# ScalarE's tanh-form GELU function in place of a GELU built from square, product, tanh and product

### What does this kernel compute?

```python
def conv_ffn(h, w_up, conv_w, conv_b, w_down):          # first block, D_FF = 2816
    up = h @ w_up
    up = causal_depthwise_conv(up, conv_w) + conv_b     # 3 taps
    gate, val = jnp.split(up, 2, axis=-1)
    return (jax.nn.gelu(gate) * val) @ w_down           # gelu: the tanh form

def hybrid_mixer(xn, ...):                              # second block
    proj = jnp.einsum('bsd,de->bse', xn, w_in)
    ...
    u = jax.nn.gelu(u_g)
    vg = rms_norm_2(jax.nn.gelu(v_g), g_gmlp_v)
    mix = spatial_product(w_spatial * tri, vg) + b_spatial
    gated = u * mix
    y_g = head_rms(gated) * g_gmlp_out
    ...
```

### What was edited?

The GELU of the FFN and of the second mixer becomes one activation function of ScalarE. The two multiplications around the tanh on VectorE go, with their waits; the result is the GELU itself and not its double, so the factor 0.5 goes and the epsilon of the two norms behind it is scaled to match. The GELU of the first block's state-space branch keeps its old form. All other lines stand in the order they had.

```diff
@@ FFN, ScalarE @@
                 act.wait_ge(conv_g, j + 1)
-                act.activation(fs[:, b, 0], acc[:, b, 0], ACT.Square).then_inc(gelu_sq, 1)
+                act.activation(fs[:, b, 0], acc[:, b, 0], ACT.Gelu_apprx_tanh).then_inc(gelu_th, 1)
                 weights_high(max(UNIT_AT[("fv", j)] + 2 + SPLIT_RING, HIGHS.get(j, (0, 0))[1]))
                 if j == 3:
                     later_params()
...
-                act.wait_ge(gelu_in, j + 2)
-                act.activation(fs[:, b, 0], fs[:, b, 0], ACT.Tanh, scale=GELU_K * GELU_C).then_inc(gelu_th, 1)
@@ second mixer, ScalarE @@
             for i in range(TT):
-                act.mul(gv[:, i], pb.bank(("vg", i))[:], rstd[:, i:i + 1])
-                act.activation(gvs[:, i], pb.bank(("vg", i))[:], ACT.Square, scale=rstd[:, i:i + 1]
+                act.activation(gv[:, i], pb.bank(("vg", i))[:], ACT.Gelu_apprx_tanh, scale=rstd[:, i:i + 1]
                                ).then_inc(p_freed["act"], 1)
             weights_high(UNIT_AT["o2", 1] + 1)
...
-            for i in range(TT):
-                gelu_tanh(FT + 1 + i, gvs[:, i])
             act.wait_ge(if_ready, 1)
             link(act.activation(ifr[:, 2], ifr[:, 1], ACT.Abs))
             link(act.activation(ifr[:, 2], ifr[:, 2], ACT.Exp, scale=-1.0))
             act.activation(ifr[:, 2], ifr[:, 2], ACT.Ln, bias=1.0).then_inc(if_ln, 1)
             for i in range(TT):
-                act.wait_ge(vb_ready, i + 1)
+                act.wait_ge(*pb.read(("vg", i)))
                 act.activation(gvs[:, i], gv[:, i], ACT.Square, accum_out=vsum[:, i:i + 1]).then_inc(vsq, 1)
...
             def evict_ug(i):
                 act.wait_ge(used, UNIT_AT["ug", 2 * i + 1] + 1)
-                act.copy(two(ug, i), pb.bank(("ug", i))[:])
-                act.activation(two(ugs, i), pb.bank(("ug", i))[:], ACT.Square).then_inc(p_freed["act"], 1)
+                act.activation(two(ug, i), pb.bank(("ug", i))[:], ACT.Gelu_apprx_tanh).then_inc(p_freed["act"], 1)
...
             weights_high(UNIT_AT["qk2", 1] + 1)
-            gelu_tanh(FT + 3, two(ugs, 0))
             evict_ug(1)
             act.wait_ge(gt_done, 1)
...
             weights_high(UNIT_AT["qk2", 5] + 1)
-            gelu_tanh(FT + 4, two(ugs, 1))
             evict_o(0)
             decayed(0)
@@ FFN, VectorE @@
                 ins.then_inc(conv_g, 1)
                 low_of(LOWS[j][1])
+                low_of(LOWS[j][2])
                 dve.wait_ge(conv_g, j + 1)
-                dve.wait_ge(gelu_sq, j + 2)
-                stt(fs[:, b, 0], fs[:, b, 0], 1.0 / GELU_C, acc[:, b, 0], ALU.add, ALU.mult).then_inc(gelu_in, 1)
-                low_of(LOWS[j][2])
                 dve.wait_ge(gelu_th, j + 2)
-                link(stt(fs[:, b, 1], fs[:, b, 0], 1.0, acc[:, b, 0], ALU.add, ALU.mult))
                 if j >= 3:
                     dve.wait_ge(used, UNIT_AT[("dn", j - 3)] + 1)
-                link(stt(hid32[:, b], fs[:, b, 1], 0.5, acc[:, b, 1], ALU.mult, ALU.mult))
+                link(tt_(hid32[:, b], fs[:, b, 0], acc[:, b, 1], ALU.mult))
@@ second mixer, VectorE @@
-            for i in range(TT):
-                dve.wait_ge(*pb.read(("vg", i)))
-                gelu_inner(gv[:, i], gvs[:, i])
...
-            for i in range(TT):
-                gelu_twice(FT + 1 + i, gv[:, i], gvs[:, i]).then_inc(vb_ready, 1)
...
             weights_low("qk2", 0)
-            dve.wait_ge(*pb.read(("ug", 0)))
-            gelu_inner(two(ug, 0), two(ugs, 0))
             weights_low("qk2", 1)
-            gelu_twice(FT + 3, two(ug, 0), two(ugs, 0))
             weights_low("qk2", 4)
...
             decay_in(0)
-            dve.wait_ge(*pb.read(("ug", 1)))
-            gelu_inner(two(ug, 1), two(ugs, 1))
             decay_in(1)
-            gelu_twice(FT + 4, two(ug, 1), two(ugs, 1))
```

More of the change, by code:

```diff
@@ L913, in _ @@
             for i in range(TT):
-                act.mul(gv[:, i], pb.bank(("vg", i))[:], rstd[:, i:i + 1])
-                act.activation(gvs[:, i], pb.bank(("vg", i))[:], ACT.Square, scale=rstd[:, i:i + 1]
+                act.activation(gv[:, i], pb.bank(("vg", i))[:], ACT.Gelu_apprx_tanh, scale=rstd[:, i:i + 1]
                                ).then_inc(p_freed["act"], 1)
             weights_high(UNIT_AT["o2", 1] + 1)
-            def gelu_tanh(g, scratch):
-                act.wait_ge(gelu_in, g + 1)
-                act.activation(scratch, scratch, ACT.Tanh, scale=GELU_K * GELU_C).then_inc(gelu_th, 1)
-            for i in range(TT):
-                gelu_tanh(FT + 1 + i, gvs[:, i])
             act.wait_ge(if_ready, 1)
@@ L1615, in _ @@
                 dve.wait_ge(vsq, i + 1)
-            link(ts(ms[:, 0:TT], vsum, -0.5 / 512, ALU.mult, -2.0 * EPS, ALU.add))
+            link(ts(ms[:, 0:TT], vsum, -0.5 / 512, ALU.mult, -0.5 * EPS, ALU.add))
             link(rsqrt(TT))
@@ L1696, in _ @@
             dve.wait_ge(*xb.read(("mix", 1)))
+            dve.wait_ge(*pb.read(("ug", 1)))
             tt_(gm, gm, ug, ALU.mult).then_inc(gm_ready, 1)
@@ L1717, in of_branch @@
             def of_branch(bank, o):
-                return ts(o, bank[:, 0:16], -0.5 / 64, ALU.mult, -2.0 * EPS, ALU.add)
+                return ts(o, bank[:, 0:16], -0.5 / 64, ALU.mult, -0.5 * EPS, ALU.add)
             def of_heads(first_head):
```

### What does the profiler show before the change?

The page is one execution under the profiler, slowest core; times in us unless marked ns, Lnnn a source line. Parts: engine busy times, 40 slices in busy tenths (PEclk is TensorE's granted clock), DMA queues, the critical chain, the costliest instruction groups (busy, mean ns, idle before and its releaser), DMA issues.

```text
span 1129.9 us, 17641 instructions
## 1 busy us (share of the span) xinstructions
PE 1087.6 (96%) x6992; PEld 792.8 (70%) x6992; DVE 648.0 (57%) x1312; ACT 395.9 (35%) x662; POOL 6.0 (1%) x21
## 2 busy tenths in 40 slices
PE   9989999999999899998999989999999999999995
PEld 5978778987899899998799984444444444444442
DVE  4999996756468999988899752222222222222213
ACT  5512326446364565555675321111111111111112
POOL 2000000000000000000000000000000000000000
PEclk9999999999999999999999989999999999999998
DMA  7544323544245667774533598999999999999994
GB/s 293 170 149 137 106 91 111 172 168 131 75 150 183 210 225 240 247 262 166 181 130 125 203 387 344 421 420 421 419 420 420 421 421 421 421 420 421 420 421 170
DMA packets 56835, 302.61 MB, mean 268 GB/s; under 512 B 6576, under 2 KB 7472, under 8 KB 32176
## 3 DMA queue, kind: packets, MB, share of 16 engines
q1 hardware_dynamic: 53568, 287.60, 66.1%
q10 hardware_dynamic: 3184, 13.87, 3.4%
HBM read 300.39 MB, written 1.05 MB: 267 GB/s over the span
## 4 chain that ended last, share of the span: by engine, by line
PE 76%; DVE 11%; DMA 8%; ACT 2%; issue 2%; ACTq 0%; SPq 0%; DVEq 0%
PE psum L1961 75%; DVE arena L1114 3%; DVE w_low L1114 3%; DMA arena<-in_experts 2%; DMA spare<-in_experts 2%; DMA sq<-in_experts 2%; DVE arena L1117 2%; ACT w_high L634 1%; DVE rt L1117 0%; PE psum L2630 0%; DVE h_low L1114 0%; DMA arena<-in_memT 0%; ACT arena L873 0%; DVE sq L1114 0%; DVE h L1117 0%
## 5 line engine op out<-in xcount | busy, mean ns | idle before, releaser
L1961 PE MATMUL psum<-arena 128*64 128x512 f32 (+5 forms) x1448 | 259.3, 451 | 8.2 <-DMA arena<-in_experts 2.5
L1961 PEld LDWEIGHTS psum<-arena 128*64 128x64 f32 (+2 forms) x1448 | 135.5, 162 | 133.0 <-issue 118.3
L1114 DVE TENSOR_TENSOR w_low<-ring,w_high 128x1024 fp32r<-128x1024 f32 x146 | 176.9, 1220 | 21.5 <-ACT w_high L634 21.0
L634 ACT CAST w_high<-ring 128x1024 fp32r<-128x1024 f32 x146 | 151.1, 1044 | 30.9 <-DMA ring<-in_stream 21.3
L1961 PE MATMUL psum<-h_high,w_high 128*128 128x256 f32 x528 | 151.2, 286 | 4.0 <-DVE w_low L1114 2.5
L1961 PE MATMUL psum<-h_low,w_high 128*128 128x256 f32 x528 | 148.2, 281 | 0.0
L1961 PE MATMUL psum<-h_high,w_low 128*128 128x256 f32 x528 | 148.1, 281 | 0.0
L1961 PE MATMUL psum<-y_high,w_high 128*128 128x256 f32 x480 | 135.8, 283 | 4.1 <-DVE w_low L1114 3.1
L1117 DVE SCALAR_TENSOR_TENSOR arena<-arena,psum 128x512 f32<-128x512 f32 x40 | 27.5, 687 | 192.1 <-ACT arena L1049 185.8
L1961 PE MATMUL psum<-y_low,w_high 128*128 128x256 f32 x480 | 134.4, 280 | 0.0
L1961 PE MATMUL psum<-y_high,w_low 128*128 128x256 f32 x480 | 134.4, 280 | 0.0
(11 more groups left out here) (260 smaller groups left out, 1441.1 us busy)
## 6 DMA issues: line engine op xcount, KB each, us to landing
ring<-in_stream SPq DMA_DIRECT2D x180, 512.0 KB, 3.5
arena<-in_experts SPq DMA_DIRECT2D x85, 1024.0 KB, 26.2
parts<-in_experts SPq DMA_DIRECT2D x27, 1024.0 KB, 26.4
ring<-in_experts SPq DMA_DIRECT2D x27, 1024.0 KB, 26.1
spare<-in_experts SPq DMA_DIRECT2D x16, 1024.0 KB, 26.8
x<-in_experts SPq DMA_DIRECT2D x9, 1024.0 KB, 25.7
arena<-in_experts ACTq DMA_DIRECT2D x8, 1024.0 KB, 7.0
sq<-in_experts SPq DMA_DIRECT2D x8, 1024.0 KB, 26.5
```

The costliest lines, as they stand in the source:

```text
L634: act.copy(wh[:, high_slot(m)], ring[:, n_ % RING]).then_inc(hi_ready, 1)
L1114: return dve.tensor_tensor(o, a, b, op)
L1961: return pe.matmul(o, a, b, start=start, stop=stop, skip_group_check=True)
```

### What were the times without the change?

| what | value |
|---|---|
| median of 3 runs | 1130.48 us (1128.76 to 1131.59) |
| profiled execution: time, span | 1131.74 us, 1129.9 us |
| granted TensorE clock, mean | 0.994 |
| TensorE busy | 1087.6 us (96%) |
| VectorE busy | 648.0 us (57%) |
| ScalarE busy | 395.9 us (35%) |
| chain of work that ended last | PE 76%, DVE 11%, DMA 8%, ACT 2%, issue 2% |

### What was expected?

TensorE was taken to bound the kernel up to about 665 us, then the experts' stream at 420 GB/s. From 1130.5 us, less 4.8 at the FFN's two ends, plus 0.2 in the mixer: 1125.9 us, range 1122.0 to 1130.0.

### Did it help?

About level: a run takes 0.41% less time than it did.

The changed kernel takes 1126.6 us (median of 7 runs, 1125.7 to 1128.29) beside 1131.02 us for the kernel before (7 runs, 1128.76 to 1134.52). The ratio is 0.9959, 95% interval 0.9947 to 0.9972: about 4.4 us faster.

What follows compares the result with a forecast made beforehand.

Steps and rivals of the forecast that it cites:

- That the middle is worth nothing: FFN from 380 to 500 us: TensorE busy 119.98 of 120 us, so the change is worth nothing there.
- The start: 3.5 us booked: FFN's start, 360 to 380 us: 3.5 of TensorE's 4.23 us idle time taken back.
- The failed step: FFN's start: first three steps save about 0.85, 0.85 and 1.3 us on VectorE, covering most of the first stall.
- The end: 1.3 us booked: FFN's end, 510 to 527 us: 1.3 of TensorE's 1.37 us idle time taken back.
- The mixer: 0.2 us lost booked: Second mixer: no gain, and 0.2 us lost to added table loads on ScalarE, which has slack there.
- the stall of 1.08 us behind the mixer's GELUs that the prediction left standing: Second mixer, 585 to 587 us: TensorE's stall hangs on a weight cast behind a copy that stays; nothing booked.
- The count of loads: Second mixer: GELU alternating with Exp and Ln gives about four more table loads, 1283 ns each, if tables aren't shared.
- The strongest way to the other side: Loads delay weight casts, all four cost 1.28 us, FFN's start stays ring-bound: 1134.3 us; slower by over 0.3%: chance 0.08.
- That the experts' stream shifts with its start: Behind about 665 us: experts' loads, streamed at 420 GB/s and released by used experts, shift with the stream's start.

### Why was the prediction right about the sum, and where its steps missed?

The prediction was 1125.9 us, made of a gain of 3.5 us at the FFN's start, 1.3 us at its end, nothing in between, and a loss of 0.2 us in the mixer. Measured were 1126.6 us. The sum came out near by luck, as a term that was too large by 1.4 us and one that was too small by 0.9 nearly cancel; that the change pays at the FFN's two ends and nowhere else was foreseen.

**The cause.** The gain of 4.4 us is the shrinking of TensorE's stalls at the two ends of the FFN, where it waits for operands that VectorE makes: by the starts of the same matmuls in both traces, 2.11 us over the first steps and 2.18 us over the last. With the FFN's part of the change alone the kernel took 1126.87 us beside 1133.86 us for the kernel before (ratio 0.9941, 0.9923 to 0.9959), and the two gains were 2.12 and 2.19 us; of the rest of those 7 us some 1.3 go with the granted clock (the runs of the kernel before at 0.991 to 0.994, as in these runs, have a median of 1132.6 us) and 1.4 stay open. With the mixer's part alone it took 1132.4 us beside the same 1133.86 (ratio 0.9991, 0.9971 to 1.0011), and the gains were -0.11 and 0.02 us.

**That the middle is worth nothing: right.** TensorE is busy 119.98 of the 120 us from 380 to 500 us before and all 120 after, and its lead after the change (how much earlier the same matmul starts), 1.12 us, doesn't change from step 5 to the last down products. With the old GELU put back in 14 of the 22 steps the kernel took 1127.66 us (ratio 0.9949, 0.9930 to 0.9967). Some 12 us of saved VectorE work (14 steps with two operations of 422 ns) had no price.

**The start: 3.5 us booked, 2.1 measured.** The failed step is the one that said the first three steps save about 0.85, 0.85 and 1.3 us on VectorE and that this covers most of the stall (4.24 us idle from 360 to 380 us by that window's row, not 4.23). The operations went, but VectorE came to wait where it had worked. From a step's first tap to the operation behind the split of its result VectorE took 5.96, 5.94 and 4.86 us in steps 0 to 2 before, and 6.80, 5.48 and 3.49 after: step 0 got longer by 0.84 us, step 1 gave 0.46 and only step 2 the 1.37 that was booked for it. When TensorE started again behind the stall that follows step 2 (370.22 before, 370.26 after) it had gained 0.95 us. The other 1.16 us came with step 3, which the prediction did not book: VectorE had waited 1.54 us there for a tanh that stood in ScalarE's order behind the issuing of six small transfers (372.27 to 375.84 us), the GELU stands ahead of them, and TensorE's stalls before 379.80 and 382.93 went whole. VectorE's timeline in the kernel after, steps 0 and 1:

```profile
351.22 1.22 DVE L1102 TENSOR_TENSOR w_low<-ring,w_high 128x1024 fp32r<-128x1024 f32 x1
354.05 1.23 DVE L1102 TENSOR_TENSOR w_low<-ring,w_high 128x1024 fp32r<-128x1024 f32 x1 [1.61 <-ACT w_high L634]
...
360.66 1.23 DVE L1102 TENSOR_TENSOR w_low<-ring,w_high 128x1024 fp32r<-128x1024 f32 x1 [0.29 <-ACT w_high L634]
```

In these two steps of the kernel before VectorE does not wait for a high part at all; now it does for 1.90 us. The larger one is the table load of the first GELU, which the prediction did not count (it counted loads in the mixer only), ahead of the high part of the weights; ScalarE's timeline of the same run:

```profile
351.36 1.28 ACT L885 ACT_TABLE_LOAD   x1
352.65 0.42 ACT L885 ACTIVATE arena<-arena 128x256 f32<-128x256 f32 x1
352.98 1.04 ACT L634 CAST w_high<-ring 128x1024 fp32r<-128x1024 f32 x1
```

So TensorE waits 0.90 us for the operand of the first down product, where its timeline before shows no idle time. Yet the load alone is not the answer: with it moved ahead of the FFN's steps, by one GELU of a single column, the gain at the start was 2.37 and 2.76 us in two traces, against 1.99 with a tanh there that moves no load, because VectorE then waited up to 0.85 us for weights on their way through the ring. The time did not move (1126.66 us beside 1126.33 with the tanh). The work saved on one engine was spent on waiting for the engine that feeds it, and for the loads that feed that one.

**The end: 1.3 us booked, 2.18 measured.** The step took the stall from the busy time of TensorE (1.37 us idle from 510 to 527 us). By the starts of the matmuls, which otherwise follow each other at 0.117 us, the same stalls before the change are larger: 0.98 us before the matmul at 519.19, 0.17 at 522.32 and 0.70 at 525.95, and 0.10 to 0.11 us more behind the first matmul of each. That sums to 2.17 us, and all of it went: after the change no such gap is left between 514.27 us and the norm. A matmul's end is modelled and lasts 0.28 us in the records where the next one starts after 0.117, so a busy sum fills the edges of each stall, and swallowed the one at 522.32 whole. The Trainium skill has this in "Perfetto Trace Analysis", Identifying the Most-Contended Engine: the busy share of matmuls is not a good measure of how close TensorE is to its peak, and the share of its peak FLOP rate and the weight loads' busy share are to be used instead. The trace agrees: the weight loads' idle time in these three places is 1.98 us, nearer to 2.17 than the 1.37. The start's stall, too, is larger by the starts: 5.8 us from 354 to 385 us before, of which 3.8 are left.

**The mixer: 0.2 us lost booked, 0.14 us gained.** TensorE's lead grew from 2.54 to 2.68 us there, and the stall of 1.08 us behind the mixer's GELUs that the prediction left standing is there as before. The count of loads was right, four more than before in the mixer at 1283 ns each, and so was it that ScalarE has the time: it waited 2.38 us for TensorE's transposes behind the last GELU, where it had waited 0.88 us. The strongest way to the other side, loads that delay weight casts, came true at one place only, the FFN's first step, which it had not counted.

**That the experts' stream shifts with its start: right.** At the second pair's first product (698.28 us before, 693.60 after) the lead is 4.68 us, and 4.81 us near the end (1108.78 and 1103.97), at 420 GB/s in both.

The spans of the two profiles differ by 5.1 us, more than the medians. Beside the FFN's 4.29 us the kernel after came to the FFN 0.99 us late in its profile, and the clock did the rest. The granted clock of TensorE falls to its lower level (1.2 of 2.4 GHz) for some microseconds in both runs: around the experts' start in both, and behind the FFN in the run after only. TensorE's windows of the kernel before, which sat idle from 668 us:

```profile
668.00:670.00 2.00, 0.00 (x0) 0.96 0.99 414
670.00:677.00 7.00, 6.71 (x31) 0.52 0.97 396
```

And of the kernel after, behind the wait before the norm's sums and around the experts' start, where TensorE had been busy:

```profile
528.00:532.00 4.00, 4.00 (x23) 0.57 0.19 77
...
661.00:665.00 4.00, 4.00 (x23) 0.57 1.01 426
...
670.00:677.00 7.00, 6.18 (x44) 1.00 0.69 280
```

After the change the lead falls by 0.76 us across 528 to 532 us. Around the experts' start the fall after the change came ahead of a wait of TensorE for VectorE (1.29 us, 2.91 before), and behind that wait the lead is 2.60 us as it was ahead of it; before the change it came behind the same wait, and there the lead grows from 2.6 to 4.7 us. That the change moves the clock is not shown. Of the six traces with the new GELU in the FFN four have the fall behind the FFN, and so has one of the two without. Around the experts' start all eight have one, ahead of the wait in five of the six and behind it in the sixth and in both without; this may be chance, and no run was made to tell.

### What carries over to other kernels?

Where one engine is full for most of a stage, work saved on its helpers is worth only what its stalls at the stage's two ends shrink by; measure those stalls by the starts of the matmuls and not by their busy sum. At a stage's start, follow the saved time back through the engines: an operation taken from VectorE was worth nothing here where its next operand was not there yet. When a function's table comes with the change, look for its first use, since the load stands in that engine's order ahead of everything behind it.

### What did the runs show of the hardware?

- A change of table costs the load and no more here: the activation before it ends at 351.34 us, the load starts at 351.36, and the GELU at 352.65, so 1.31 us from one to the other. The Trainium skill, "ScalarE: Activation LUTs", What ACT_TABLE_LOAD costs, gives 1283 ns for the load, as in this trace, and some 1380 ns of drain besides, which no gap in this trace shows; the measurement decides.
- GELU, tanh and the identity that casts and evicts follow each other without a load: in the changed kernel the tanh at 582.92 us stands behind the GELU at 577.97 with none between, while the Exp that follows has one, 1.28 us at 583.53.
- The three runs with one more activation of a single column ahead of the FFN, and a small tensor for its result, had a slower TensorE in the FFN's middle at the same granted clock. The windows of the changed kernel and, second, of one of the two runs in which that activation is a GELU:

```profile
400.00:490.00 90.00, 90.00 (x770) 1.00 0.72 246
```

```profile
400.00:490.00 90.00, 90.00 (x761) 1.00 0.70 243
```

That is 761 matmuls instead of 769 or 770 in 90 us, and 1.48 us lost between 385.86 and 515.39 us (times of the kernel before) in each of the three, spread evenly and with no wait to be seen. With a tanh as that activation, which moves no load, it is the same, so it isn't the table load; what it is wasn't tried.
